# Interleaved score matmuls and reordered norms, turns and unit splits in a one-layer decoder kernel

**Profile.** The page is one execution under the profiler, slowest core; times in us unless marked ns, Lnnn a source line. Parts: engine busy times, 40 slices in busy tenths (PEclk is TensorE's granted clock), DMA queues, the critical chain, the costliest instruction groups (busy, mean ns, idle before and its releaser), DMA issues.

```text
span 778.7 us, 11152 instructions; the slowest of 8 cores (774.9 to 778.7 us)
## 1 busy us (share of the span) xinstructions
PE 754.3 (97%) x4512; PEld 720.4 (93%) x4512; DVE 444.0 (57%) x758; ACT 299.7 (38%) x444; POOL 117.8 (15%) x92
## 2 busy tenths in 40 slices
PE   5899999999999999999999999998999999889997
PEld 5899999999999999999999999998999878778885
DVE  4756363534536353453635344377993547889984
ACT  5752222122122212212221131268443456787772
POOL 0310101000010100001010000565682100000000
PEclk9999999999999999999999999998999999999999
DMA  8426122111311311131121111312561304999991
GB/s 232 141 64 208 55 72 91 55 55 55 109 55 57 99 63 55 55 109 55 55 88 74 55 55 55 109 55 68 150 188 42 115 1 104 306 290 336 322 328 68
DMA packets 26418, 88.52 MB, mean 114 GB/s; under 512 B 2944, under 2 KB 5248, under 8 KB 26368
## 3 DMA queue, kind: packets, MB, share of 16 engines
q1 hardware_dynamic: 26224, 87.46, 35.3%
q10 hardware_dynamic: 144, 0.36, 0.2%
HBM read 87.28 MB, written 0.52 MB: 113 GB/s over the span
## 4 chain that ended last, share of the span: by engine, by line
PE 85%; DVE 5%; DMA 3%; ACT 3%; issue 1%; SPq 1%; POOL 1%; ACTq 0%; DVEq 0%; POOLq 0%
PE ps L1126 28%; PE ps L1128 27%; PE ps L1127 27%; DMA h<-in_stream 2%; DMA h<-in_xT 1%; DVE wl L795 1%; DVE xl L807 1%; DVE scales L402 1%; ACT wh L497 1%; PE ps L1281 1%; DVE xl L795 1%; DVE h L854 1%; PE ps L1370 1%; ACT xh L506 1%; POOL scales L402 1%
## 5 line engine op out<-in xcount | busy, mean ns | idle before, releaser
L1126 PE MATMUL ps<-xh,wh 128*128 128x352 f32 (+1 forms) x832 | 269.4, 324 | 9.6 <-DVE xl L807 9.5
L1127 PE MATMUL ps<-xl,wh 128*128 128x352 f32 (+1 forms) x832 | 268.0, 322 | 0.0
L1128 PE MATMUL ps<-xh,wl 128*128 128x352 f32 (+1 forms) x832 | 267.9, 322 | 0.0
L1126 PEld LDWEIGHTS ps<-xh,wh 128*128 128x128 f32 x832 | 158.4, 190 | 9.9 <-issue 9.4
L1127 PEld LDWEIGHTS ps<-xl,wh 128*128 128x128 f32 x832 | 158.3, 190 | 0.0
L1128 PEld LDWEIGHTS ps<-xh,wl 128*128 128x128 f32 x832 | 158.2, 190 | 0.0
L497 ACT ACTIVATE wh<-wraw 128x1024 fp32r<-128x1024 f32 x106 | 107.1, 1048 | 123.8 <-PE ps L1128 115.6
L1126 PE MATMUL ps<-kh,wh 128*128 128x352 f32 x352 | 113.9, 323 | 0.0
L1127 PE MATMUL ps<-kl,wh 128*128 128x352 f32 x352 | 113.2, 322 | 0.0
L1128 PE MATMUL ps<-kh,wl 128*128 128x352 f32 x352 | 113.2, 322 | 0.0
L854 DVE SCALAR_TENSOR_TENSOR h<-ps,h 128x352 f32<-128x352 f32 x176 | 87.8, 522 | 37.0 <-PE ps L1128 37.0
(11 more groups left out here) (205 smaller groups left out, 864.2 us busy)
## 6 DMA issues: line engine op xcount, KB each, us to landing
wraw<-in_stream SPq DMA_DIRECT2D x116, 512.0 KB, 4.5
h<-in_stream SPq DMA_DIRECT2D x24, 512.0 KB, 10.6
tmp<-in_stream SPq DMA_DIRECT2D x6, 512.0 KB, 10.3
turned<-in_stream SPq DMA_DIRECT2D x6, 512.0 KB, 9.7
scales<-in_stream SPq DMA_DIRECT2D x6, 512.0 KB, 9.3
h<-in_xT SPq DMA_DIRECT2D x8, 352.0 KB, 9.8
wraw<-in_stream SPq DMA_DIRECT2D x4, 256.0 KB, 5.5
out<-hq SPq DMA_DIRECT2D x2, 256.0 KB, 2.0
```

What stands on the lines that cost most here:

```text
L1126: nc.tensor.matmul(o, lhs_hi, rhs_hi, start=start, stop=False)
L1127: nc.tensor.matmul(o, lhs_hi, rhs_lo, start=False, stop=False)
L1128: return nc.tensor.matmul(o, lhs_lo, rhs_hi, start=False, stop=stop)
```

**Starting point.**

| | before |
|---|---|
| time, median of 3 runs | 780.9 us (780.33 to 790.96) |
| profiled execution: time, span | 780.53 us, 778.7 us |
| PE, DVE, ACT, POOL busy | 97%, 57%, 38%, 15% |
| matmul lines L1126, L1127, L1128 in the chain that ended last | 28%, 27%, 27% |
| PE waits, the longest, at the start of the program | 9.5 us |

**Reference program.**

```python
h = x + 0.5 * swiglu(rms(x), w_gate, w_up, w_down)            # FFN1
u = rms(h) @ w_in                                             # q, k, v, conv a, conv gate
q, k = rms per head
attn = softmax over three dilated causal windows (128/1, 512/4, 2048/16), merged by their log-sum-exp
conv = silu(layernorm(causal_depthwise_conv31(a * sigmoid(gate))))
h = h + concat(attn, conv) @ w_out
h = h + 0.5 * swiglu(rms(h), w_gate2, w_up2, w_down2)         # FFN2
```

**Modification.** The two heads of a pair take turns, matmul by matmul, in the scores; value tile 1 goes to bank 6; the third key statistic moves into the middle of value tile 0. In the second norm each half has its own counter of additions, the far half's squares follow each high part at once, its additions come ahead of its low parts, and the near half's additions move ahead of two weight units on GpSimd. The far half's last four low parts come after the first convolution gate. The interleave of convolution steps, the order of turns and output row blocks, the place of the first FFN2 units beside the third norm, and the last chunk's turn are changed too.

```diff
+def ahead(c):
+    return (0, 2)[c] if c < 2 else 3
 def down_unit(c, f):
...
               ("weights", U_FFN2 + 1), ("probs", 4), ("probs", 5), ("weights", U_FFN2 + 2), ("probs", 6), ("weights", U_FFN2 + 3),
-              ("weights", U_FFN2 + 4), ("head", 4), ("head", 5), ("probs", 7), ("weights", U_FFN2 + 5), ("weights", U_FFN2 + 6),
+              ("probs", 7), ("weights", U_FFN2 + 4), ("head", 4), ("head", 5), ("weights", U_FFN2 + 5), ("weights", U_FFN2 + 6),
               ("head", 6), ("head", 7)]
...
-        V_BANKS = (7, 0, 7, 6, 7, 6)
+        V_BANKS = (7, 6, 7, 6, 7, 6)
...
         norms = {ph: {k: sem(f"{ph}_{k}") for k in
-                      ("sq", "acc", "stat", "root", "inv", "spread", "scale", "along", "hi", "lo0", "lo1")}
+                      ("sq", "acc0", "acc1", "stat", "root", "inv", "spread", "scale", "along", "hi", "lo0", "lo1")}
                  for ph in ("ffn1", "proj")}
...
                 if d == 1:
-                    eng.tensor_tensor(acc[:, t, :], squares[0], squares[1], ALU.add).then_inc(m["acc"], 1)
+                    eng.tensor_tensor(acc[:, t, :], squares[0], squares[1], ALU.add).then_inc(m[f"acc{t}"], 1)
                 else:
-                    eng.wait_ge(m["acc"], 7 * t + d - 1)
-                    eng.tensor_tensor(acc[:, t, :], acc[:, t, :], squares[d % 4], ALU.add).then_inc(m["acc"], 1)
+                    eng.wait_ge(m[f"acc{t}"], d - 1)
+                    eng.tensor_tensor(acc[:, t, :], acc[:, t, :], squares[d % 4], ALU.add).then_inc(m[f"acc{t}"], 1)
...
                         lo_part(n)
+            add_squares(pool, "proj", 0)
             lo_part(U_CONV + 4)
             lo_part(U_CONV + 5)
-            add_squares(pool, "proj", 0)
             lo_part(U_CONV + 6)
-            lo_part(U_CONV + 7)
...
                 pool.tensor_tensor(tmp[:, p % 2, 0:CONV], tmp[:, p % 2, 0:CONV], along[:, 0, C0:HALF], ALU.mult).then_inc(sig_scaled, 1)
+                if p == 0:
+                    lo_part(U_CONV + 7)
                 lo_part(U_Q + 2 * p)
...
                 m = norms[ph]
-                if t or d >= 4:
-                    act.wait_ge(m["acc"], 7 * t + max(d - 4, 1) if d >= 4 else d + 4)
+                if d >= 4:
+                    act.wait_ge(m[f"acc{t}"], max(d - 4, 1))
+                elif t:
+                    act.wait_ge(m["acc0"], d + 4)
                 nc.scalar.activation(squares[d % 4], h[:, d, th(t)], ACT.Square).then_inc(m["sq"], 1)
...
                 norm_hi("proj", 1, d)
-                if d >= 4:
-                    square("proj", 1, d - 4)
-            hi_part(U_CONV + 6)
+                square("proj", 1, d)
             norm_root("proj", 0)
             norm_spread("proj", 0)
-            for d in range(4, DT):
-                square("proj", 1, d)
-            hi_part(U_CONV + 7)
+            hi_part(U_CONV + 6)
             norm_along("proj", 0)
...
                 nc.scalar.activation(tmp[:, p % 2, 0:CONV], tmp[:, p % 2, 0:CONV], ACT.Sigmoid).then_inc(sig_done, 1)
+                if p == 0:
+                    hi_part(U_CONV + 7)
                 if p == 1:
...
                     act.wait_ge(hq_turned, 1)
-                    act.wait_ge(norms["proj"]["acc"], 14)
+                    act.wait_ge(norms["proj"]["acc1"], 7)
                     nc.scalar.activation(hq[:, :], flat(ps, 4, D), ACT.Copy).then_inc(hq_ready, 1)
...
             k_hi(1)
+            k_square(3)
             k_spread(2)
-            k_square(3)
...
             hi_part(U_WO + 3)
+            k_root(3)
             v_out(0)
-            k_root(3)
             k_hi(2)
...
                                      accum_out=sm[:, S_N3 + c:S_N3 + c + 1]).then_inc(n3["sq"], 1)
+            for n in next_units(0):
+                hi_part(n)
             act.wait_ge(n3["sum"], 1)
...
                 new = next_units(c)
-                for n in new[:3]:
+                for n in new[:ahead(c)]:
                     hi_part(n)
...
                     turned_hi(c - 1)
-                for n in new[3:]:
-                    hi_part(n)
+                    for n in new[ahead(c):]:
+                        hi_part(n)
                 act.wait_ge(f2["gu"], 4 * c + 4)
...
                         lo_part(6 * c + 11)
-                    if last and q >= 3:
-                        norm_lo("proj", (q - 3) // 8, (q - 3) % 8)
-            for d in (5, 6, 7):
+                    if last and 3 <= q < 3 + DT:
+                        norm_lo("proj", 0, q - 3)
+                    if last and q >= DT + 3:
+                        add_squares(dve, "proj", 1, [q - DT - 2])
+            add_squares(dve, "proj", 1, range(DT - 2, DT))
+            inverse("proj", 0)
+            for d in range(DT // 2):
                 norm_lo("proj", 1, d)
-            inverse("proj", 0)
-            add_squares(dve, "proj", 1)
...
-            between = {(0, 4): lambda: inverse("proj", 1), (0, 20): lambda: linear_unit(1), (1, 8): lambda: conv_gate(2),
-                       (1, 24): lambda: linear_unit(2), (2, 2): lambda: conv_gate(3), (2, 14): lambda: linear_unit(3),
+            between = {(0, 4): lambda: inverse("proj", 1), (0, 16): lambda: linear_unit(1), (1, 4): lambda: conv_gate(2),
+                       (1, 20): lambda: linear_unit(2), (1, 28): lambda: conv_gate(3), (2, 10): lambda: linear_unit(3),
                        (3, 2): query_sums, (3, 6): lambda: k_copy(0), (3, 18): query_norm}
             conv_gate(0)
+            for d in range(DT // 2, DT):
+                norm_lo("proj", 1, d)
             conv_gate(1)
...
             nc.vector.reciprocal(sm[:, S_N3 + 4:S_N3 + 5], sm[:, S_N3 + 3:S_N3 + 4]).then_inc(n3["inv"], 1)
+            for n in next_units(0):
+                lo_part(n)
...
                 new = next_units(c)
-                for n in new[:3]:
+                for n in new[:ahead(c)]:
                     lo_part(n)
...
                     turned_lo(c - 1)
-                for n in new[3:]:
-                    lo_part(n)
+                    for n in new[ahead(c):]:
+                        lo_part(n)
                 s = slice(2 * (c % 2), 2 * (c % 2) + 2)
...
                 m, bank = norms[ph], STAT_BANK[ph]
-                pe.wait_ge(m["acc"], 7 * (t + 1))
+                pe.wait_ge(m[f"acc{t}"], 7)
                 for b, o in enumerate(BOFF):
...
-            def v_tile(n):
+            def v_tile(n, midway=None):
...
                 if n == 1:
-                    pe.wait_ge(ks["raw"], 6)
-                if n == 3:
                     pe.wait_ge(ks["root"], 4)
-                if n in (2, 4, 5):
-                    pe.wait_ge(v_lo, {2: 1, 4: 3, 5: 4}[n])
+                if n >= 2:
+                    pe.wait_ge(v_lo, n - 1)
                 for d in range(DT):
+                    if d == DT // 2 and midway:
+                        midway()
                     u, s = U_V + d // 2, slice((d % 2) * ATT, (d % 2 + 1) * ATT)
...
-            def score(n):
-                p, rows = n // 2, slice(DH * (n % 2), DH * (n % 2) + DH)
+            def scores(p):
                 pe.wait_ge(qs["lo"], 1)
                 pe.wait_ge(ks["lo"], p + 1)
-                if n == 0:
+                if p == 0:
                     pe.wait_ge(ks["raw"], 8)
-                elif n == 1:
-                    pe.wait_ge(v_lo, 2)
                 else:
-                    pe.wait_ge(s_masked, n - 1)
+                    pe.wait_ge(s_masked, 2 * p)
                 for c in range(0, KEYS, 512):
                     w = min(512, KEYS - c)
-                    mm = three(ps[:, score_bank(n) + c // 512, 0:w], qh[rows, p, :], ql[rows, p, :], kh[rows, p, c:c + w], kl[rows, p, c:c + w],
-                               True, True)
-                mm.then_inc(s_done, 1)
-            v_tile(0)
-            k_stats(3)
+                    for step, (q, k) in enumerate(((qh, kh), (qh, kl), (ql, kh))):
+                        for e in range(2):
+                            rows = slice(DH * e, DH * e + DH)
+                            mm = nc.tensor.matmul(ps[:, score_bank(e) + c // 512, 0:w], q[rows, p, :], k[rows, p, c:c + w],
+                                                  start=step == 0, stop=step == 2)
+                            if c + w == KEYS and step == 2:
+                                mm.then_inc(s_done, 1)
+            v_tile(0, lambda: k_stats(3))
             k_turn(2)
...
             k_turn(3)
-            score(0)
-            score(1)
-            for n in range(1, 4):
-                v_tile(n + 1)
-                score(2 * n)
-                score(2 * n + 1)
+            scores(0)
+            for p in range(1, PAIRS):
+                v_tile(p + 1)
+                scores(p)
             v_tile(5)
...
             project_out(3)
+            project_out(4)
             turn(6)
-            project_out(4)
+            turn(7)
             weighted(2)
-            turn(7)
             project_out(5)
-            project_out(6, (0,))
```

(9 more changed lines are left out.)

**Effect.** Change in run time: -0.76%.

| | before | after |
|---|---|---|
| time, median of 15 runs | 780.6 us | 775.0 us |
| ratio | | 0.9924, 95% interval 0.9908 to 0.9940 |
| profiled execution: time, span | 780.53, 778.7 us | 775.74, 773.9 us |

A forecast was written before the change was run, and what follows sets the result against it. The prediction took TensorE, busy for 97% of the span, to bound the kernel. Its terms, 1.8 + 1.6 + 3 + 1.5 + 1 - 1 = 7.9 us, gave 773.0 us, between 767.5 and 778.5.

The forecast's parts named there:

- The scores: Score matmuls: a head pair falls from 2.25 to about 1.2 us if the heads overlap; 4 us, counted as 3.
- The wait before the far statistics: Second norm: TensorE's 1.84 us wait for VectorE's additions before the far half's statistics goes; 1.8 us.
- The clock behind it: Second norm, behind that wait: clock of 0.84 over 20 us loses 3.2 us; half counted as won, 1.6 us.
- The order of the turns: Turns: their new order gives perhaps 1 us.
- The last chunk: Last stage: of 3.4 us waits for ql and y, about 1.5 go with the last turn inside the down projection.
- swallowed by the stream: Last stage, DMA share 1.00: 1 us taken off, as loads move with what is won ahead of them.
- The way to the slower side: Scores: paired matmuls don't overlap, turning costs extra, DMA stream holds the end; about 783 us; slower by over 2%: 0.03.

**Why the prediction was right in its range and where it missed.**

The forecast was 773.0 us, 7.9 less than before; measured were 775.0 and 5.9 less. The main cause of the gain is the scores: the stretch from first score to first turn went from 30.3 to 27.6 us, because the two heads' matmuls now run side by side throughout. Next come two gains of about the same size: the last matmuls of FFN1's down projections with 1.2 us, for which the forecast had no term, and the order of turns and output blocks with 1.1 us. Of the forecast's terms, the two for the second norm failed. The moved convolution steps and key statistics changed nothing: their stretch took 70.9 and then 71.0 us.

- **The scores, forecast 3 us: measured 2.8.** The size was right partly by luck, and the reason only in part. The forecast read 2.25 us from the first pair, took it for all four and came to 4 us, of which it counted 3 because no row that it had read showed an overlap. In the kernel before only the first pair took 2.25 us; the other three took 1.78 and overlapped in part already. With 1.21 us a pair after the change, 1.0 us is won in the first pair and 0.6 in each of the others. The two heads use different halves of the array's rows, and their matmuls do run side by side. But alternating them is not needed. With three matmuls of one head and then three of the other the pair still took 1.22 us; with six and then six, and no wait between, 1.79. The Trainium skill, page "TensorE: Matmul & The Clock Gate", section "The mechanism", says that TensorE pulls a weight load ahead of running matmuls when it goes to other rows. The trace agrees in that the two heads' matmuls overlap. The same page, in its list of what overlaps, says that matmuls themselves start strictly in program order; with three and three the pair took no longer than in turn, and by the records the second head's first matmul starts together with the first head's. The measurement decides.
- **The wait before the far statistics, forecast 1.8 us: failed.** That wait went, but a new one of 3.23 us came before the near half's statistics, where 0.4 had been. The forecast looked at the order of one engine and took the length of its instructions as given. The change had also moved two low parts of GpSimd, of 2.4 us each and more, to the moment in which VectorE's additions run, and an addition with both inputs in SBUF then takes 2.28 us instead of 0.51. With these low parts held back until the additions were done, the additions took 0.51 us and the wait was gone, but TensorE waited 3.3 us at the next norm step instead. The same collision had stood some 8 us earlier in the kernel before, where it stretched a low part of VectorE to 2.30 us and held up the last down projections of FFN1; moving it won the 1.2 us there. With the whole second norm put back to its old order, the 1.2 us were lost again, and the kernel as a whole was as fast within the interval (its ratio to the kernel before was 0.9933, the change's 0.9924: 0.7 us, 1.6 either way). The Trainium skill, page "SBUF — State Buffer", section "Who interferes with whom", says that a VectorE instruction with two SBUF inputs contends with a GpSimd instruction that reads SBUF, and that the port pair which they share is an exclusive lock. The trace agrees: the slow additions ended 0.4 us after a GpSimd low part did, and the down additions between them, which read PSUM, kept their 0.51 us.
- **The clock behind it, forecast 1.6 us: failed.** Between 540 and 560 it was 0.91 instead of 0.84, but the low stretch had come earlier: behind the new wait the clock was at 0.50 from 530 to 535 on core 0 and 0.66 on core 1. From the first convolution matmul to the turned queries the kernel took 22.1 us instead of 22.4. With the 1.2 us ahead of that, the second norm's new order shows 1.5 us in these executions, where the forecast had 3.4.
- **The order of the turns, forecast 1 us:** the stretch is 1.1 us shorter, and the wait of 1.4 us for a low part before a turn is gone. No run puts this order back alone, so the cause is read from the trace.
- **The last chunk, forecast 1.5 us, less 1 us swallowed by the stream: both were too small.** Some 2.7 us of waits for y and ql went (1.1 to 0.4, then 1.1 and 0.9 to none), of which the forecast counted 1.5, and on the median core 2 us of waits for late weights came in their place. In the profiled execution the stage went from 96.5 to 96.3 us. In four other kernels with the same FFN2 code it took 95.5 to 95.8, so 0.7 to 1 us is likelier. The forecast tied the loss to loads that move with what is won ahead of the last stage. But with FFN2's old order put back and everything ahead of it kept, four of six cores waited at most 0.1 us for late weights, so it is mostly FFN2's own gain that the stream takes back. That kernel was slower than the change by 2.7 us, give or take 2, and its stage took 0.5 to 1.3 us more; the size stays open. With half of the stream's bytes left out the stage took 93.6 us, TensorE did not wait for weights, and the kernel was 2.0 us faster than the change, give or take 2.1.

The way to the slower side that the forecast named, score matmuls that don't overlap, did not come about.

**What to carry to other kernels.**

Matmuls that use half the rows shared the array's time where those of the other half followed within three or four places and no semaphore wait that was still open stood between them; order such groups in blocks of three, not of six. Read a cost from every repetition of a group, not from the first alone: here one pair took 2.25 us and three took 1.78. Before moving a GpSimd instruction, look at what VectorE runs in that moment: here those with both inputs in SBUF were held until GpSimd's ended, and shifting the GpSimd instruction only moved the stall: from late down projections (1.2 us) to a wait of 3.2 us, and then to another of 3.3. When the DMA share of a stage is near 1.00, price a saving there by what TensorE waits once it arrives early, not by the wait that goes.

**What was not expected of the hardware.**

- TensorE ran matmuls of one half of the rows beside those of the other even where they stood three places behind in the program: a pair of heads in 1.22 us with three and three, 1.21 in turn, 1.79 with six and six.
- VectorE's addition of 352 columns with both inputs in SBUF took 2.28 us beside a GpSimd low part and 0.51 without it. With the low parts later, four of VectorE's own low parts took 7.61 us instead of 2.04.
- The clock fell by core: in one execution after the change the second norm took 21.1 us on three cores and 24.0 to 24.2 on two, with the same wait of 3.2 to 3.3 us on all.
